# Hybrid decoder step: VectorE splits a weight slot before the rotary arithmetic, and later makes the low halves of the sample rows

## The chip, the cores and the metric

The kernel runs on one core of a Trainium2 chip. The metric is the device time of one execution in microseconds (us). Before the change the median of three runs is 1677.48 us (1677.35 to 1677.94). The profile is of one execution whose time was 1677.35 us; its instructions span 1675.8 us, and 1.55 us lie around the span.

The core has TensorE (PE, matrix products; PEld is its weight load), VectorE (DVE), ScalarE (ACT), GpSimd (POOL) and SyncE (SP, which issues the weight transfers). Each engine executes its own list of instructions in order, and they meet at semaphores.

## The reference, cut to what matters

One step of a two-layer decoder over 528 prompt tokens (16 meta tokens and 512) and 8 running sequences of 4 sample tokens, 560 columns in all. Each layer has four HGRN2 heads and four retention heads, an output projection, a layer norm, a convolutional feed-forward block and a second norm. What concerns the change is the retention head:

```python
q_r = rotary(heads(rq, RT_HEADS), pos)
k_r = rotary(heads(rk, RT_HEADS), pos) * (RT_DK ** -0.5)

def retention_block(s0, q, k, v):
    ...
    scores = jnp.einsum('bthk,bshk->bhts', q, k) * decay[None]
    o = jnp.einsum('bhts,bshv->bthv', scores, v) + jnp.einsum('bthk,bhkv->bthv', q, s0) * q_dec[...]
    s_new = jnp.exp(c * log_gamma)[...] * s0 + jnp.einsum('bshk,bshv->bhkv', k * k_dec[...], v)
    return s_new, o
```

For the running sequences `s0` is the stored state of each sequence, and `s_new` is written out.

## The kernel before, in words

**The big products.** All activations lie transposed, 128 rows of features by 560 columns of tokens. Each fp32 product is made of three fp16 products: the weights are split into a high half WH and a low half WL, the activations into XH and XL. ACT makes WH (L837) and DVE makes WL from it (`split_lo`, L1169, which waits for the semaphore `w_hi`). A weight unit of 128x2048 lies in one of two slots, 0 and 1; SP loads the next unit into a slot once `split_lo` has read the old one.

**The pass.** The projections of a head are four tiles: tile 0 and tile 1 from slot 0 (key and query), tile 2 and tile 3 from slot 1 (value and gate). Tiles 0 and 2 go to bank pair 0 of the accumulator ACC, tiles 1 and 3 to pair 1, so tile 3 cannot start before the query in pair 1 has been read. A tile has 8 steps of 6 matmuls (L517), and the 32 steps of a pass are the slots 0 to 31 of a table: while PE makes the projections of head p+1, the smaller matmuls of head p stand between its steps. For a retention head `RT_SLOTS` puts the transposes (L654, L660, L661) at 4 to 6, the five jobs of scores (L669) at 6 to 10, the prompt's final state (L679) at 12, the sample steps (L631) at 14 and 15, the output (L691, L637, L639) at 15 and 16, the centring of the output (L702) at 21 and 22 and the variance (L707, L708) at 29. PE, too, goes through this in the written order: a matmul that waits holds all behind it. Three passes of this kind in each layer are the body of a loop (p = 0, 1, 2), six in the program. The last head's small steps stand in the output projection, where no rotary arithmetic runs.

**The sample rows.** ACT copies the transposed keys and values of the sample tokens to KV3 (fp16) and KVF (fp32) and announces `tok_ready`. DVE makes the low half, KVF minus KV3, in `low_sample_rows` (two instructions of line L1219) and announces `kv_low`. POOL waits for `kv_low`, spreads the values over the sequences into VX (L424) and announces `vx_ready`. The first sample step of PE (L631) waits for `vx_ready`. DVE then adds its result to the decayed states (L1432 decays, L1328 adds).

**The rotary arithmetic.** `rotate` reads a tile out of ACC in three instructions (L1285, L1286, L1287), announces `acc_read`, and adds the two parts in a fourth (L1291). For the key it is called by `rt_key`, for the query by `rt_query`, whose L1291 also waits until the output of the head before has been made.

**ACT in a retention pass.** After the copies of the transposes ACT makes WH of slot 1, then copies the final state (L994) and, once the output of PE is complete, the output itself (L997, L998), and only then makes WH of slot 0 (L837).

**DVE in a retention pass**, as written: the scores' masks (L1421, L1424) with the low sample rows ahead of the fourth job, `split_lo` of slot 1, the key's `rotate`, the states, the query's `rotate`, `split_lo` of slot 0, two small copies (L1302, L1303), the gate (L1312) and the copies of the centred output (L1439), from which ACT makes the squares (L1003) that the variance needs.

Of the kernel before, what the change touches and what calls it, by code (L numbers as in the profile page):

```python
# [36 lines left out]
HEADS = 4  # L37
# [138 lines left out]
def hybrid_decoder_step(nc, x_prompt, x_sample, state_hgrn, state_ret, state_conv, meta_tokens, emb_ln_g, emb_ln_b,  # L176
# [23 lines left out]
    with ExitStack() as ctx:  # L200
# [106 lines left out]
        def halves(ap):  # L307
            return ap.rearrange("p (a n) -> p a n", a=2)
# [24 lines left out]
        def twice(t):  # L333

            return t[:, T:T + 2 * TS].rearrange("p (a t) -> p a t", a=2)
# [116 lines left out]
        def _(pe):  # L452
            mm = nc.tensor.matmul

            def job(scr, bank):

                _, free = scr.job(bank)
                pe.wait_ge(scr_read[bank], free)
# [705 lines left out]
        def _(dve):  # L1164
            tt, ts, stt = nc.vector.tensor_tensor, nc.vector.tensor_scalar, nc.vector.scalar_tensor_tensor

            def split_lo(s, j, width=UNIT):
                dve.wait_ge(w_hi[s], j + 1)
                stt(out=WL[:, s, 0:width], in0=stage[:, s, 0:width], scalar=W_SCALE, in1=WH[:, s, 0:width],  # L1169
                    op0=ALU.mult, op1=ALU.subtract).then_inc(w_lo[s], 1)  # L1170
# [44 lines left out]
            def low_sample_rows(hh):  # L1215

                dve.wait_ge(tok_ready, hh + 1)
                for n, rows_ in enumerate((slice(2 * TS, TS3), slice(TS, 2 * TS))):
                    tt(KV3[rows_, n, :], KVF[rows_, n, :], KV3[rows_, n, :], ALU.subtract)  # L1219
                dve.drain().then_inc(kv_low, 1)  # L1220

            def hg_gate(l, p, tile, low_rows=None):
                n = l * HEADS + p
                dve.wait_ge(acc_full, 1 + tile + 1)
                ts(halves(Fb[:, 0:T]), ACC[:, 0, :, 0:HALF], INV_W, CLAMP, ALU.mult, ALU.max).then_inc(acc_read[0], 1)
                dve.drain().then_inc(f_ready, 1)
                if low_rows is not None:
                    low_rows()

                dve.wait_ge(lnf_parts, n + 1)  # L1230
                tt(Fb[:, 0:T], Fb[:, 0:T], T2[:, 0:T], ALU.add).then_inc(f2_ready, 1)  # L1231
                tt(T3[:, 0:T], T3[:, 0:T], T2[:, 0:T], ALU.subtract)
                dve.drain()
                ts(T3[:, 0:T], T3[:, 0:T], LOG_F_MIN, None, ALU.max)
                dve.drain()

                nc.vector.tensor_tensor_scan(B[:, 0:T], keep, T3[:, 0:T], 0.0, ALU.mult, ALU.add)  # L1237
                dve.drain()

            def hg_query_clamp(l, p):  # L1240
                dve.wait_ge(acc_read[1], 1 + l * ACC_TILES + 2 * p + 1)
                ts(T1[:, 0:T], Q[:, 0:T], CLAMP, None, ALU.max).then_inc(q_clamped, 1)

            def hg_exponents(l, p):

                tt(T3[:, 0:TP].rearrange("p (c t) -> p c t", t=C), bcast(B[:, C - 1:TP:C], C),
                   B[:, 0:TP].rearrange("p (c t) -> p c t", t=C), ALU.subtract)
                tt(T3[:, TP:T].rearrange("p (b t) -> p b t", t=DEC_SEQ), bcast(B[:, TP + DEC_SEQ - 1:T:DEC_SEQ], DEC_SEQ),
                   B[:, TP:T].rearrange("p (b t) -> p b t", t=DEC_SEQ), ALU.subtract)
                for n, h in enumerate(LEVELS):  # L1250
                    tt(Z[:, n, :].rearrange("p (b t) -> p b t", t=2 * h), B[:, 0:TP].rearrange("p (b t) -> p b t", t=2 * h),  # L1251
                       bcast(B[:, h - 1:TP:2 * h], 2 * h), ALU.subtract)
                tt(DK[:, :].rearrange("p (b t) -> p b t", t=A), B[:, 0:TP].rearrange("p (b t) -> p b t", t=A),
                   bcast(B[:, AT:TP:A], A), ALU.subtract).then_inc(diff_ready, 1)
# [29 lines left out]
            def rotate(c, dst, before_write=None):  # L1284
                tt(halves(T1[0:64, 0:T]), ACC[64:P, c, :, 0:HALF], halves(sinT[64:P, :]), ALU.mult)  # L1285
                tt(halves(T1[64:P, 0:T]), ACC[0:64, c, :, 0:HALF], halves(sinT[0:64, :]), ALU.mult)  # L1286
                tt(halves(T2[:, 0:T]), ACC[:, c, :, 0:HALF], halves(cosT), ALU.mult).then_inc(acc_read[c], 1)  # L1287
                dve.drain()
                if before_write is not None:
                    dve.wait_ge(*before_write)  # L1290
                tt(dst[:, 0:T], T1[:, 0:T], T2[:, 0:T], ALU.add)  # L1291

            def rt_key(tile, keys_free=None):
                dve.wait_ge(acc_full, 1 + tile + 1)
                rotate(0, KE, keys_free)

            def rt_query(l, p, j, tile, mixed):
                dve.wait_ge(acc_full, 1 + tile + 1)
                rotate(1, QD, None if mixed is None else (ot_full, mixed))
                split_lo(0, j)  # L1300
                dve.drain()
                tt(QS[:, TP:T], QD[:, TP:T], tab[:, ds(cols["q_dec"][0] + p * TS, TS)], ALU.mult)  # L1302
                nc.vector.tensor_copy(twice(KE), KE[:, TP:T].unsqueeze(1).to_broadcast([P, 2, TS]))  # L1303
                dve.drain().then_inc(ew_ready, 1)

            def clamp_gate(hh):
                dve.wait_ge(g_raw, hh + 1)
                ts(R[:, :], G[:, 0:T], CLAMP, None, ALU.max).then_inc(g_clamped, 1)

            def out_gate(hh):  # L1310
                dve.wait_ge(g_sig, hh + 1)
                tt(G[:, 0:T], G[:, 0:T], R[:, :], ALU.mult).then_inc(g_ready, 1)  # L1312
                dve.drain()
# [96 lines left out]
            def rt_a(l, p, scr):  # L1410
                hh = l * 2 * HEADS + HEADS + p
                bank = 1
                for job in RT_JOBS:
                    if job is RT_JOBS[3]:
                        low_sample_rows(hh)
                    full, _ = scr.job(bank)
                    dve.wait_ge(scr_full, full)
                    for i, t0, t1, o in job:
                        r = P if i < 4 else TAIL
                        u, w = t0 - i * P, t1 - t0  # L1420
                        last = tt(PTR[0:r, RT_OFF[i] + u:RT_OFF[i] + u + w], SCR[0:r, bank, o:o + w],  # L1421
                                  tab[0:r, ds(decay_at + p * TP + u, w)], ALU.mult)
                    if job is RT_JOBS[-1]:
                        last = tt(PTSS[:, :], SCR[0:TS, bank, TAIL:TAIL + TS], tab[0:TS, ds(cols["mask_rt"][0] + p * TS, TS)], ALU.mult)  # L1424
                    last.then_inc(scr_read[bank], 1)
                    bank = 1 - bank
                dve.drain().then_inc(pts_ready, 1)
# [31 lines left out]
            def group(l, g, head, kind, stages=(None,) * 4, mixed=None, after_hgrn=False):  # L1459

                a, b, c, d, *steps = stages
                j, tile = l * SLOT_UNITS + g, l * TILES + 4 * g
                hh = l * 2 * HEADS + kind * HEADS + head
                if a is not None:
                    a()
                split_lo(1, j)
                hgrn_rows = (lambda: low_sample_rows(hh - 1)) if steps else None
                if kind == 0:
                    hg_gate(l, head, tile, hgrn_rows)
                    hg_query_clamp(l, head)  # L1470
                    if b is not None:
                        b()
                    hg_exponents(l, head)
                    if d is not None:
                        out_gate(hh - 1)
                    hg_query(l, head, j + 1, mixed, steps)
                else:
                    rt_key(tile, (tok_ready, hh) if after_hgrn else None)
                    if after_hgrn:
                        hgrn_rows()  # L1480
                    if b is not None:
                        b()
                    for step in steps:
                        step()
                    if steps:
                        out_gate(hh - 1)
                    rt_query(l, head, j + 1, tile + 1, mixed)
                if c is not None:
                    out_gate(hh - 1)
                    c()  # L1490
                if d is not None:
                    d()
                clamp_gate(hh)
# [48 lines left out]
            with dve.Fori(0, DEPTH) as l:  # L1542
# [8 lines left out]
                    group(l, p + HEADS + 1, p + 1, 1, rt_stages(l, p), ot0 + 2 + HEADS + 2 * p)  # L1551
                a, *others = rt_stages(l, HEADS - 1)
                a()
                out_gate((l + 1) * 2 * HEADS - 1)
                for stage_ in others:
                    stage_()
# [73 lines left out]
RT_JOBS = [[(0, 0, SPLIT, 0)], [(0, SPLIT, TP, 0)], [(1, P, TP, 0)],  # L1630
           [(2, 2 * P, TP, 0), (3, 3 * P, TP, TP - 2 * P)], [(4, 4 * P, TP, 0)]]
# [40 lines left out]
```

## Time and profile before

| what | value |
| --- | --- |
| median of three runs | 1677.48 us |
| the profiled execution | 1677.35 us |
| its span | 1675.8 us |
| PE busy (matmuls) | 1523.1 us, 91% |
| PEld busy | 1233.0 us, 74% |
| DVE busy | 915.6 us, 55% |
| ACT busy | 662.5 us, 40% |
| POOL busy | 154.4 us, 9% |
| mean granted TensorE clock | 0.945 of full speed |

PE is the engine that is busy longest, and the chain of waits that ends last runs along it for most of the span. A busy share is a mean over stages: in the loop passes of this change PE is nearly always busy, in the layer norms it stands. The granted clock has two levels, 1.0 (2.4 GHz) and 0.5 (1.2 GHz); at the lower one a matmul takes twice as long.

### The profile page before, as it was taken

The page shows a single profiled execution, that of the slowest core. Times are in us where ns is not written, and L with a number is a line of the kernel's source. Part 1 is how long each engine was busy: PE and PEld are TensorE (multiplying, and loading weights), DVE is VectorE, ACT ScalarE, POOL GpSimd, SP SyncE. Part 2 cuts the span into 40 slices and gives each one's busy share as a digit, 9 for nine tenths or more (in the row PEclk, how much of TensorE's full clock was granted, in tenths as well). Part 3 has the DMA queues.
Part 4 walks back from the last instruction along what each step waited for, and adds up shares of the span by engine and source line. Part 5 has one row for each costly group of instructions (what it writes and reads, how often), then busy time and mean ns, then how long its engine had stood idle before and what let it go on. Part 6 is the DMA issues. An engine that isn't in the chain of part 4 may idle for free.

```text
span 1675.8 us, 31447 instructions
## 1 busy us (share of the span) xinstructions
PE 1523.1 (91%) x12075; PEld 1233.0 (74%) x12075; DVE 915.6 (55%) x1437; ACT 662.5 (40%) x960; POOL 154.4 (9%) x126
## 2 busy tenths in 40 slices
PE   4699999999699999999867999999969999999994
PEld 3477788777488888788746778877757888887883
DVE  4767756535665555533276776555466555553334
ACT  3745533332543343412154553343236333342123
POOL 2111111110300000000031111111030000000003
PEclk8799999988899999999978999998889999999996
DMA  6133223222033223232321224322112322323321
GB/s 200 44 84 94 78 78 89 93 64 76 25 101 100 89 86 100 58 104 86 85 69 53 77 78 115 88 77 77 63 53 76 100 87 88 100 63 89 92 62 53
DMA packets 175035, 138.05 MB, mean 82 GB/s; under 512 B 5064, under 2 KB 169192, under 8 KB 174776
## 3 DMA queue, kind: packets, MB, share of 16 engines
q1 hardware_dynamic: 168192, 113.46, 22.9%
q0 software_dynamic: 5408, 18.60, 4.0%
q10 hardware_dynamic: 1372, 5.16, 0.9%
q8 instruction: 40, 0.66, 0.2%
q14 instruction: 23, 0.19, 0.0%
HBM read 125.12 MB, written 12.07 MB: 82 GB/s over the span
## 4 chain that ended last, share of the span: by engine, by line
PE 74%; DVE 12%; ACT 6%; issue 4%; DVEq 2%; ACTq 1%; DMA 1%; SPq 0%
PE ACC L517 63%; DVE WL L1169 1%; PE SCR L669 1%; PE OT L691 1%; DVE X L1209 1%; PE OT L639 1%; DVE Fb L1231 1%; DVE Z L1251 1%; ACT Z L899 1%; PE SCR L734 1%; PE SCR L552 1%; ACT WH L837 1%; DVE B L1237 1%; PE SCR L679 1%; DVE shared L1375 1%
## 5 line engine op out<-in xcount | busy, mean ns | idle before, releaser
L517 PE MATMUL ACC<-XH,WH 128*128 128x280 f16 x2432 | 498.2, 287 | 62.4 <-DVE XL L1212 44.0
L517 PE MATMUL ACC<-XL,WH 128*128 128x280 f16 x2432 | 497.8, 287 | 0.0
L517 PE MATMUL ACC<-XH,WL 128*128 128x280 f16 x2432 | 497.5, 287 | 0.0
L517 PEld LDWEIGHTS ACC<-XH,WH 128*128 128x128 f16 x2432 | 238.8, 101 | 126.0 <-DVE XL L1212 46.5
L1169 DVE SCALAR_TENSOR_TENSOR WL<-stage,WH 128x2048 f16<-128x2048 f32 (+1 forms) x116 | 246.3, 2123 | 147.2 <-ACT WH L837 137.3
L517 PEld LDWEIGHTS ACC<-XL,WH 128*128 128x128 f16 x2432 | 241.4, 99 | 56.5
L517 PEld LDWEIGHTS ACC<-XH,WL 128*128 128x128 f16 x2432 | 241.5, 99 | 56.1
L837 ACT ACTIVATE WH<-stage 128x2048 f16<-128x2048 f32 (+1 forms) x116 | 204.9, 1766 | 96.6 <-PE ACC L517 80.8
L517 PE MATMUL ACC<-shared,WH 128*128 128x280 f16 x1408 | 225.2, 283 | 0.4 <-issue 0.3
L517 PEld LDWEIGHTS ACC<-shared,WH 128*128 128x128 f16 x1408 | 137.6, 98 | 30.9 <-issue 0.9
L517 PE MATMUL ACC<-shared,WL 128*128 128x280 f16 x704 | 141.5, 283 | 0.0
L415 POOL TENSOR_TENSOR X<-X,T 128x560 f32<-128x560 f32 x40 | 65.3, 1664 | 424.9 <-ACT T L849 424.9
L844 ACT ACTIVATE E<-X 128x560 f32 (+1 forms) x32 | 21.5, 671 | 193.2 <-DVEq L1191 193.2
L517 PE MATMUL ACC<-OHL,WH 128*128 128x280 f16 x512 | 89.9, 302 | 6.0 <-DVE X L1189 6.0
L1189 DVE SCALAR_TENSOR_TENSOR X<-ACC,X 128x560 f32 (+1 forms) x32 | 23.7, 740 | 110.0 <-PE ACC L517 109.3
L1109 ACT ACTIVATE T<-ACC 128x560 f32<-128x560 f32 x44 | 28.1, 638 | 136.1 <-PE ACC L517 135.7
L517 PEld LDWEIGHTS ACC<-shared,WL 128*128 128x128 f16 x704 | 68.9, 98 | 15.0
L517 PEld LDWEIGHTS ACC<-OHL,WH 128*128 128x128 f16 x512 | 52.7, 105 | 22.6 <-DVE X L1189 7.0
L1598 DVE SCALAR_TENSOR_TENSOR Fb<-ACC,Fb 128x560 f32<-128x560 f32 x22 | 16.3, 742 | 91.7 <-PE ACC L517 91.7
L424 POOL TENSOR_TENSOR VX<-KV,tab 96x1024 f16<-96x1024 f16 x16 | 30.2, 1888 | 322.3 <-DVEq L1220 322.3
L1581 DVE COPY AS<-T 128x32 f32<-128x32 f32 x44 | 8.0, 182 | 90.1 <-ACTq L1112 89.6
L517 PE MATMUL ACC<-OHL,WL 128*128 128x280 f16 x256 | 55.4, 300 | 0.0
(245 smaller groups left out, 1765.2 us busy)
## 6 DMA issues: line engine op xcount, KB each, us to landing
stage<-in_w_in_dram SPq DMA_DIRECT2D x64, 512.0 KB, 5.2
stage<-in_w_a_dram SPq DMA_DIRECT2D x44, 512.0 KB, 4.4
stage<-in_w_b_dram SPq DMA_DIRECT2D x44, 512.0 KB, 4.5
stage<-in_w_down_dram SPq DMA_DIRECT2D x32, 384.0 KB, 3.3
stage<-in_w_down_dram SPq DMA_DIRECT2D x32, 320.0 KB, 3.6
out_dram<-shared POOLq DMA_DIRECT2D x16, 512.0 KB, 3.9
stage<-in_w_o_dram SPq DMA_DIRECT2D x16, 512.0 KB, 4.0
shared<-in_state_hgrn_dram POOLq DMA_DIRECT2D x8, 512.0 KB, 5.5
```

The costliest lines, as they stand in the source:

```text
L415: nc.gpsimd.tensor_tensor(X[:, m, :], X[:, m, :], MU[:, 0:T], ALU.subtract).then_inc(ln_sub, 1)
L424: nc.gpsimd.tensor_tensor(VX[:, :, :], KV3[:, 1:2, :].to_broadcast([TS3, DEC_BATCH, P]), bcast(seqm[0:TS3, :], P), ALU.mult).then_inc(vx_r ...
L517: last = mm(ACC[:, acc, h, 0:HALF], lhs, x[:, xk + k, h * HALF:(h + 1) * HALF], start=begin, stop=end)
L552: last = mm(SCR[0:left.shape[1], bank, c * C // 2:(c + 1) * C // 2], left, right, start=True, stop=True)
L639: last = mm(OT[:, 1, TP - SPLIT + DEC_SEQ * b:TP - SPLIT + DEC_SEQ * (b + 1)], S0b[:, b, :], qs[:, TP + DEC_SEQ * b:TP + DEC_SEQ * (b + 1) ...
L669: last = mm(SCR[0:rows_, bank, o:o + t1 - t0], KE[:, i * P:i * P + rows_], QD[:, t0:t1], start=True, stop=True)
L679: last = mm(SCR[:, 0, 0:P], KTOK[0:r, i * P:(i + 1) * P], VTOK[0:r, i * P:(i + 1) * P], start=(i == 0), stop=(i == 4))
L837: f(WH[:, s, 0:width], stage[:, s, 0:width], ACT.Copy, scale=W_SCALE).then_inc(w_hi[s], 1)
L844: f(SQT[:, 0:T], src, ACT.Square).then_inc(sq_ready, 1)
L1109: f(halves(AX[c][:, 2:2 + T]), ACC[:, c, :, 0:HALF], ACT.Copy, scale=INV_W)
L1169: stt(out=WL[:, s, 0:width], in0=stage[:, s, 0:width], scalar=W_SCALE, in1=WH[:, s, 0:width], op0=ALU.mult, op1=ALU.subtract).then_inc(w_l ...
L1189: stt(out=halves(row(m)), in0=ACC[:, c, :, 0:HALF], scalar=INV_W / ALPHA, in1=halves(row(m)), op0=ALU.mult, op1=ALU.add).then_inc(acc_read ...
```

## The change

It moves three calls on DVE and touches no other engine's list. In `rt_query` the split of slot 0 stands ahead of the query's `rotate`. `low_sample_rows` leaves the loop over the scores' jobs; for the three heads of the loop it stands behind the key's `rotate`, for the last head behind the scores.

```diff
             def rt_query(l, p, j, tile, mixed):
                 dve.wait_ge(acc_full, 1 + tile + 1)
+                split_lo(0, j)
                 rotate(1, QD, None if mixed is None else (ot_full, mixed))
-                split_lo(0, j)
                 dve.drain()
...
                 for job in RT_JOBS:
-                    if job is RT_JOBS[3]:
-                        low_sample_rows(hh)
                     full, _ = scr.job(bank)
...
                     if after_hgrn:
                         hgrn_rows()
+                    if c is not None:
+                        low_sample_rows(hh - 1)
                     if b is not None:
                         b()
...
                 a()
+                low_sample_rows((l + 1) * 2 * HEADS - 1)
                 out_gate((l + 1) * 2 * HEADS - 1)
```

DVE's list in the loop pass, from the third job of the scores to the decay of the states, before the change (KV is the pair of KV3 rows, `shared` here PTR and the states):

```order
L1421 TENSOR_TENSOR shared<-SCR,tab 128x400 [waits scr_full]
L1219 TENSOR_TENSOR KV<-KVF,KV 32x128 [waits tok_ready]
L1421 TENSOR_TENSOR shared<-SCR,tab 128x272 [waits scr_full]
L1421 TENSOR_TENSOR shared<-SCR,tab 16x16 [waits scr_full]
L1424 TENSOR_TENSOR PTSS<-SCR,tab 32x32
L1169 SCALAR_TENSOR_TENSOR WL<-stage,WH 128x2048 [waits w_hi1]
L1285 TENSOR_TENSOR T<-ACC,tab 64x560 [waits acc_full]
L1291 TENSOR_TENSOR KE<-T 128x560
L1432 TENSOR_SCALAR shared<-shared,tab 128x1024
```

The same stretch after the change (the lines below the removed one count two less):

```order
L1419 TENSOR_TENSOR shared<-SCR,tab 128x400 [waits scr_full]
L1419 TENSOR_TENSOR shared<-SCR,tab 128x272 [waits scr_full]
L1419 TENSOR_TENSOR shared<-SCR,tab 16x16 [waits scr_full]
L1422 TENSOR_TENSOR PTSS<-SCR,tab 32x32
L1169 SCALAR_TENSOR_TENSOR WL<-stage,WH 128x2048 [waits w_hi1]
L1285 TENSOR_TENSOR T<-ACC,tab 64x560 [waits acc_full]
L1291 TENSOR_TENSOR KE<-T 128x560
L1219 TENSOR_TENSOR KV<-KVF,KV 32x128 [waits tok_ready]
L1430 TENSOR_SCALAR shared<-shared,tab 128x1024
```

The low rows have moved behind the last two jobs of the scores, a split and the key's `rotate`.

DVE's list at the query of the same pass, as one piece of the difference (- before, + after):

```order
+L1168 REGISTER_ALU
+L1169 SCALAR_TENSOR_TENSOR WL<-stage,WH 128x2048
 L1285 TENSOR_TENSOR T<-ACC,tab 64x560
 L1286 TENSOR_TENSOR T<-ACC,tab 64x560
@@ -248,20 +250,17 @@
 L1290 ISA
 L1291 TENSOR_TENSOR QD<-T 128x560
-L1168 REGISTER_ALU
-L1169 SCALAR_TENSOR_TENSOR WL<-stage,WH 128x2048
```

The split of slot 0 now stands ahead of the instructions that empty accumulator pair 1. The lists of PE, ACT, POOL and SP are the same instruction for instruction.

## Rows read from the trace of the kernel before

**Rows 1.** The page's chain that ended last, by engine, share of the span.

```profile
PE 74%; DVE 12%; ACT 6%; issue 4%; DVEq 2%; ACTq 1%; DMA 1%; SPq 0%
```

**Rows 2.** Timeline of PE: start us, us, engine, line, operation [idle before <-releaser].

```profile
320.21 0.71 PE L669 MATMUL SCR<-QD,KE 128*128 128x264 f32 x2 [0.21 <-ACT KVF L983]
...
328.88 0.38 PE L631 MATMUL SCR<-VX,KV 96*128 96x512 f16 x1
...
333.79 1.95 PE L639 MATMUL OT<-QS,shared 128*128 128x4 f32 x16
...
347.51 0.61 PE L707 MATMUL OT<-shared,tab 128*128 128x264 f32 x2
```

**Rows 3.** Timeline of DVE in the same pass of the loop.

```profile
322.95 0.58 DVE L1219 TENSOR_TENSOR KV<-KVF,KV 32x128 f16<-32x128 f32 x2
323.77 0.66 DVE L1421 TENSOR_TENSOR shared<-SCR,tab 128x272 f32<-128x272 f32 x2 [0.23 <-PE SCR L669]
...
325.31 2.37 DVE L1169 SCALAR_TENSOR_TENSOR WL<-stage,WH 128x2048 f16<-128x2048 f32 x1 [0.29 <-issue]
...
330.06 0.74 DVE L1291 TENSOR_TENSOR KE<-T 128x560 f32<-128x560 f32 x1
330.71 0.75 DVE L1432 TENSOR_SCALAR shared<-shared,tab 128x1024 f32<-128x1024 f32 x1
...
333.11 0.74 DVE L1285 TENSOR_TENSOR T<-ACC,tab 64x560 f32<-64x560 f32 x1 [0.21 <-issue]
...
335.78 0.74 DVE L1291 TENSOR_TENSOR QD<-T 128x560 f32<-128x560 f32 x1 [0.42 <-PE OT L639]
338.69 2.29 DVE L1169 SCALAR_TENSOR_TENSOR WL<-stage,WH 128x2048 f16<-128x2048 f32 x1 [2.17 <-ACT WH L837]
...
342.61 0.81 DVE L1439 COPY shared<-SCR 128x264 f32<-128x264 f32 x2 [0.16 <-issue]
```

**Rows 4.** Timeline of POOL in the same pass.

```profile
323.64 1.89 POOL L424 TENSOR_TENSOR VX<-KV,tab 96x1024 f16<-96x1024 f16 x1 [11.24 <-DVEq L1220]
```

**Rows 5.** Timeline of ACT in the same pass.

```profile
336.07 0.41 ACT L998 ACTIVATE shared<-OT 128x296 f32<-128x296 f32 x1
336.75 1.91 ACT L837 ACTIVATE WH<-stage 128x2048 f16<-128x2048 f32 x1 [0.27 <-issue]
```

**Rows 6.** Timelines of DVE and POOL, first retention projections.

```profile
216.83 0.74 DVE L1291 TENSOR_TENSOR KE<-T 128x560 f32<-128x560 f32 x1 [0.44 <-ACTq L932]
217.58 0.58 DVE L1219 TENSOR_TENSOR KV<-KVF,KV 32x128 f16<-32x128 f32 x2
...
218.28 1.89 POOL L424 TENSOR_TENSOR VX<-KV,tab 96x1024 f16<-96x1024 f16 x1 [21.20 <-DVEq L1220]
```

**Rows 7.** Timelines of DVE and PE, last head, in the output projection.

```profile
364.79 0.74 DVE L1312 TENSOR_TENSOR G<-G,shared 128x560 f32<-128x560 f32 x1 [0.23 <-issue]
...
367.04 0.60 PE L631 MATMUL SCR<-VX,KV 96*128 96x512 f16 x2
```

**Rows 8.** The chain in order of time: start us, us, what.

```profile
335.74 5.27 PE ACC L517 x30
341.01 0.45 PE SCR L702 x2
...
342.17 0.50 PE SCR L702 x2
342.67 5.00 PE ACC L517 x42
```

**Rows 9.** Timeline of PE, behind two of its gaps.

```profile
82.29 0.65 PE L517 MATMUL ACC<-XH,WH 128*128 128x280 f16 x2 [8.18 <-DVE WL L1169]
...
393.81 0.80 PE L517 MATMUL ACC<-OHL,WH 128*128 128x280 f16 x4 [3.00 <-DVE X L1189]
```

**Rows 10.** Windows: stretch, us, PE busy, granted clock, DMA share, GB/s.

```profile
298.60:302.00 3.40, 3.40 (x17) 0.50 0.11 34
...
82.30:87.00 4.70, 4.70 (x31) 0.50 0.69 191
87.00:91.00 4.00, 4.00 (x45) 1.00 0.17 42
...
394.20:397.60 3.40, 3.40 (x17) 0.50 0.95 308
261.70:268.30 6.60, 6.60 (x54) 1.00 0.17 50
```

## The prediction

> **What bounds the kernel now.** I read the page's chain first. Three quarters of it is PE [rows 1], so a microsecond that DVE saves counts only where PE waits for it. The changed lines are all in the retention passes, so the next view was PE's timeline of one such pass, p = 2 of the first layer. Between 316 and 350 us PE has one gap, of 0.21 us, and it waits there for ACT's copies and not for DVE [rows 2]. In the other passes it is at most some tenths more. A pass is bound by PE's own work, and there is nothing for a reordering of DVE to win, except the clock. The question is only whether a step that moves later still comes before PE wants it.
>
> Then DVE's and POOL's timelines of the same pass, read side by side with PE's. The low sample rows start at 322.95 and VX starts on POOL at 323.64, 0.69 later, and takes 1.89, to 325.53 [rows 3, 4]. PE's first sample step starts at 328.88 without a wait [rows 2]. So the chain low rows, VX, sample step has 3.35 us of slack today.
>
> **The low sample rows of the loop passes.** They move behind the last two jobs of the scores, a split of 2.37 us and the key's four rotary instructions. None of these starts earlier for it: the fourth job of the scores waited 0.23 us for PE behind the low rows, so it starts at 323.77 with or without them [rows 3]. The key's last instruction ends at 330.06 + 0.74 = 330.80. The order "key's add, low rows, VX" exists already in the first retention projections: the add ends at 217.57, the low rows start at 217.58 and VX at 218.28 [rows 6]. That gives VX a start at 330.80 + 0.01 + 0.70 = 331.51 and an end at 333.40. With 0.1 us from there to PE (an estimate, the order of the 0.11 us between the low rows' end at 323.53 and VX at 323.64 [rows 3, 4]) the first sample step starts at 333.50 in place of 328.88. PE stands 4.6 us, and everything in its list waits with it: the second half of tile 1, the output, tiles 2 and 3. Nothing ahead of it can fill the gap, since PE goes in order. The slack of 3.35 us is overdrawn by a delay of 7.9 us of the low rows. Six passes: 6 x 4.6 = 27.6 us. Below this I see no way: DVE's stretch from 325.31 to 330.80 is closed but for hundredths. Above it there is one, the decay of the states, which now stands directly behind the low rows and starts with VX.
>
> On the decay: it takes 0.75 us for 1024 columns, where a sum of two fp32 operands takes 0.74 us for 560 [rows 3]. The Trainium skill (SBUF — State Buffer, section "SBUF: two separate sides") says that VectorE in a two-port mode and GpSimd take a shared port pair in turn, whoever starts first holding it for the whole instruction. By it VX would start up to 0.75 us later and the sum would be 4.5 us more. No run here shows the two side by side.
>
> **The last head.** Its low rows now stand behind the scores, where today the gate starts at 364.79 [rows 7]. VX would start 0.69 later, at 365.48, end at 367.37 and reach PE at 367.47; PE starts the step at 367.04 today. That is 0.43 us, twice, 0.9 us.
>
> **The split of slot 0 ahead of the query's rotate.** Its input WH comes late: ACT makes it behind the copies of the complete output, 336.75 to 338.66 [rows 5]. Today DVE empties accumulator pair 1 before that, from 333.11 on, and idles 2.17 us before the split [rows 3]. Now it idles with pair 1 full, splits from 338.69 to 340.98 and then rotates: three instructions of some 0.75 us end at 343.3. Measured from the end of PE's output, 335.74 [rows 8], pair 1 is free after 7.6 us. PE wants it for tile 3 after tile 2, 48 matmuls of 5.00 / 42 = 0.119 us, 5.7 us, and the two centrings, 0.45 and 0.50 us [rows 8]: 6.7 us at full clock (as at 261.70 to 268.30 [rows 10]). So PE waits 0.9 us in a pass where its clock is full there. Behind tile 3's start the variance is due 3.6 us later (five steps of 6 x 0.119). The fourth rotary instruction, the two copies and the gate follow the rotate, so the copies of the centred output end some 3.0 us later than today's 343.42 [rows 3], ACT's squares likewise, at 347.3, against a variance that PE would reach at 335.74 + 7.6 + 3.6 = 346.9: another 0.4 us. Together 1.3 us. Where the clock is low for 3.4 us behind the output, as in this pass (30 matmuls take 5.27 instead of 3.57 us, 1.70 lost [rows 8]), PE comes 1.7 us later and neither wait arises. I take 1.3 us in half of the six passes, 3.9 us; bounds 0 and 7.8 us. The first retention projections have this order too. There WH of slot 0 is made well ahead of the output and the query's last instruction waits for PE anyway, so I count nothing; the bound below is also nothing, since no engine waits for the split there. SP may load slot 0 earlier there, which is hidden behind a whole pass.
>
> **The clock.** A gap of 4.6 us is new, and PE's clock falls in gaps. Behind the one of 8.18 us PE runs at 0.5 until 87.0, 4.7 us [rows 9, 10], which loses 2.35 us; behind the one of 3.00 us it runs at 0.5 for 3.4 us, which loses 1.7 us [rows 9, 10]. I take 2.0 us for a gap of 4.6. Today four of the six passes have one low stretch of 3.4 us behind the 16 tiny matmuls of L639 (298.60 is one [rows 10]), a mean of 1.1 us per pass. If this stretch stays in half of the cases at 1.2 us, the new clock bill is 2.0 + 0.6 and the net 1.5 us per pass, 9 us. Bounds: 0 (the gap's stretch takes the place of today's) and 3.4 us net per pass, 20 us.
>
> **The sum.** 27.6 + 0.9 + 3.9 + 9 = 41.4 us on the profiled execution of 1677.35 (span 1675.8 and 1.55 around it), which is 0.13 below the median: 1718.8 us, 2.5% slower.
>
> **Rivals.**
> *The clock bill is nothing and the query's wait is covered.* Only the stall is paid: 1677.35 + 28.5 = 1705.9 us. For it: the low stretches last 3.4 us whether the gap or the tiny matmuls cause them, and one may replace the other. Against: those behind longer gaps lasted longer.
> *The clock bill is full.* 3.4 us net in each pass, which also covers the query's wait: 1718.8 + 11.4 - 3.9 = 1726.3 us. For it: behind the restart come the fp32 output and the tiny matmuls, the work behind which the clock falls today.
> *POOL is held by the decay.* VX begins 0.75 us later in six passes: 1718.8 + 4.5 = 1723.3 us. For it: both start within a tenth of a microsecond. Against: VX started first would hold DVE instead, whose next instruction waits for PE anyway.
> *Not slower.* PE's sample step has slack that I do not see, because DVE's stretch ahead of the low rows moves up by more than 4.6 us once they are gone. Then PE's passes shift against the clock and up to four low stretches of 1.7 us vanish: 1677.35 - 6.8 = 1670.6 us. It decides when VX ends by 328.8. Against it: the split and the key's rotate alone fill 325.31 to 330.80, and the split needs the scores' masks in front of it in the list.
>
> **How the numbers follow.** Forecast 0.53, full clock bill 0.16, POOL held 0.14, no clock bill 0.13, not slower 0.04. The range runs from just below the case without a clock bill (1705.9) to above the two heavier ones together (1726.3 + 4.5 = 1730.8), with 5 us for the upper bound of the query's wait: 1703 to 1736; the forecast alone would be 1711 to 1727. A measurement of this kernel tells about 0.2%, 3.4 us, from no change. Only the last rival, and failures of the kind that the change has no effect, lie on the other side: faster 0.02, same 0.02, slower 0.96.
>
> **What would show it.** In each of six loop passes PE's L631 has an idle time of 4.4 to 5.4 us, released by POOL's VX, and the low rows start right behind the key's L1291. The last head's L631 shifts by less than 1 us. L517 at tile 3 waits for DVE's L1287 by about 1 us in passes with full clock. The granted clock falls to 0.5 around each new gap. ACT's L837 of slot 0 stands the same distance behind PE's output as today, with DVE's split directly behind it and then L1285. The prediction is wrong if L631 shows no wait, if the wait is released by anything but VX, or if the passes grow by less than 4 us each.

## The result and the profile after

The changed kernel takes 1718.84 us in the median (1717.11 to 1719.08, four runs), the kernel before in the same comparison 1677.71 us (1677.35 to 1678.58). The ratio is 1.0242 with a 95% interval of 1.0225 to 1.0260: 2.4% slower, where 1718.8 us were forecast. The profiled execution took 1719.24 us and its instructions span 1717.7 us, 41.9 us more than before. PE is busy for 1528.8 us (89%), DVE for 928.1 (54%), ACT for 662.2 (39%), POOL for 154.8 (9%), and the mean granted clock is 0.943. The page's chain by engine, which answers [rows 1]:

```profile
PE 62%; DVE 13%; issue 12%; ACT 7%; DVEq 3%; POOL 1%; ACTq 1%; DMA 1%; POOLq 0%; SPq 0%
```

PE's share of the chain falls from 74% to 62%, and POOL, which was absent, is in it. The page does not say where. The waits of PE do (who waited for whom, us in total, times, longest us):

```profile
PE SCR L631 <- POOL VX L424: 27.2, 8, 4.4
...
PE ACC L517 <- DVE T L1287: 5.3, 6, 0.9
...
PE OT L707 <- ACT shared L1003: 2.4, 6, 0.4
```

All three of these rows are new. Eight waits for VX are six of 4.4 us in the loop passes and two of 0.4 us at the last heads.

One pass of the changed kernel (p = 1 of the first layer) in PE's timeline, to be read against [rows 2]:

```profile
304.29 0.40 PE L517 MATMUL ACC<-XH,WL 128*128 128x280 f16 x2
309.09 0.60 PE L631 MATMUL SCR<-VX,KV 96*128 96x512 f16 x1 [4.39 <-POOL VX L424]
...
324.55 0.40 PE L517 MATMUL ACC<-XH,WL 128*128 128x280 f16 x2
325.84 0.41 PE L517 MATMUL ACC<-XH,WH 128*128 128x280 f16 x2 [0.89 <-DVE T L1287]
...
329.99 0.71 PE L707 MATMUL OT<-shared,tab 128*128 128x264 f32 x2 [0.39 <-ACT shared L1003]
```

The same pass on DVE and on POOL, against [rows 3, 4]:

```profile
305.62 0.74 DVE L1291 TENSOR_TENSOR KE<-T 128x560 f32<-128x560 f32 x1
306.38 0.58 DVE L1219 TENSOR_TENSOR KV<-KVF,KV 32x128 f16<-32x128 f32 x2
307.41 2.10 DVE L1430 TENSOR_SCALAR shared<-shared,tab 128x1024 f32<-128x1024 f32 x1 [0.46 <-issue]
...
321.22 2.29 DVE L1169 SCALAR_TENSOR_TENSOR WL<-stage,WH 128x2048 f16<-128x2048 f32 x1 [8.98 <-ACT WH L837]
...
325.05 0.74 DVE L1287 TENSOR_TENSOR T<-ACC,tab 128x560 f32<-128x560 f32 x1
```

```profile
307.07 1.89 POOL L424 TENSOR_TENSOR VX<-KV,tab 96x1024 f16<-96x1024 f16 x1 [19.02 <-DVEq L1220]
```

The reader is to see three things. The key's add, the low rows and VX follow one another without a hole, and PE's step starts 0.13 us behind VX (307.07 + 1.89 = 308.96). An idle time in brackets is a little less than what the wait costs, since a matmul's modelled end lies behind the start of its follower: from one start to the next it is 4.80 us in place of 0.24 (328.64 to 328.88 in the pass of [rows 2]), so the stall costs 4.56 us. By the same count the wait at tile 3 costs 1.29 - 0.24 = 1.05 us and the one at the variance 0.56 us. And DVE idles 8.98 us in front of the split, because it now waits there for ACT with accumulator pair 1 full.

**Where the 41.9 us are.** PE executes L639, the 16 tiny matmuls, once in each pass, so its starts cut the span at the same place of the program in both kernels.

| stretch | before, us | after, us | difference |
| --- | --- | --- | --- |
| start to L639 of the last HGRN2 head, layer 1 | 229.7 | 234.2 | +4.5 |
| retention heads, layer 1 | 141.6 | 161.6 | +20.0 |
| from there to the last HGRN2 head, layer 2 | 667.2 | 668.3 | +1.1 |
| retention heads, layer 2 | 141.7 | 161.3 | +19.6 |
| to the end | 495.7 | 492.4 | -3.3 |

In the first row 4.4 of the 4.5 us are there already at the first L639, 114.0 us before and 118.4 after, ahead of any instruction that the change moved; the first of these, a split, stands at 229.07 us. A window of the profile (stretch, us, PE busy, granted clock, DMA share, GB/s) shows it, here of the changed kernel; before, the granted clock is 1.00 there, as in the row 87.00:91.00 of [rows 10]:

```profile
87.00:95.60 8.60, 8.60 (x51) 0.51 0.17 43
```

The first matmuls of the layer run at 0.5 until some 95.6 us, and until 87.0 in the profiled execution of before. Both sorts occur in the kernels whose lists are those of before up to the retention heads: of the 14 profiles of this study, one of each kernel, the L639 of the first row stands at 229 to 231 us in nine and at 234 to 235 us in five. So some 4.5 us of the difference of these two profiles are a draw of the execution and not of the change. In the last row the changed kernel has less low clock: 9.6 us lost against 13.4, counted as PE's busy time in windows of 1 us times one minus the granted clock.

### The profile page after: what moved, and what is told of

Its sections match the earlier page's. It is cut to its first block, busy times and chain, and to the rows that moved or that the text cites. A ratio compares the mean times of both kernels' runs of the same rounds, so it can differ in the third digit from the quotient of the medians.

```text
span 1717.7 us, 31439 instructions
## 1 busy us (share of the span) xinstructions
PE 1528.8 (89%) x12075; PEld 1234.8 (72%) x12075; DVE 928.1 (54%) x1437; ACT 662.2 (39%) x960; POOL 154.8 (9%) x126
## 4 chain that ended last, share of the span: by engine, by line
PE 62%; DVE 13%; issue 12%; ACT 7%; DVEq 3%; POOL 1%; ACTq 1%; DMA 1%; POOLq 0%; SPq 0%
PE ACC L517 53%; DVE WL L1169 2%; PE OT L691 2%; ACT WH L837 1%; DVE X L1209 1%; PE OT L639 1%; DVE Fb L1231 1%; POOL VX L424 1%; DVE Z L1251 1%; ACT Z L899 1%; PE SCR L552 1%; PE SCR L734 1%; DVE B L1237 1%; DVE shared L1375 1%; DMA shared<-in_x_prompt_dram 1%
## 5 line engine op out<-in xcount | busy, mean ns | idle before, releaser
L415 POOL TENSOR_TENSOR X<-X,T 128x560 f32<-128x560 f32 x40 | 65.2, 1664 | 420.4 <-ACT T L849 420.4
```

Source lines behind the costliest of these rows:

```text
L415: nc.gpsimd.tensor_tensor(X[:, m, :], X[:, m, :], MU[:, 0:T], ALU.subtract).then_inc(ln_sub, 1)
```

## The experiments

The interval behind each median is that of its ratio to the kernel before, which took 1677.3 to 1677.9 us in the median of each comparison (single runs 1671.7 to 1679.5).

**Only the low rows** (`low_rows_only`). The changed kernel with one line put back:

```diff
                 dve.wait_ge(acc_full, 1 + tile + 1)
-                split_lo(0, j)
                 rotate(1, QD, None if mixed is None else (ot_full, mixed))
+                split_lo(0, j)
```

> The changed kernel with the split of slot 0 put back behind the query's rotate; only the low sample rows stay late. Theory (the stall on VX, the clock and the query's wait are three separate terms): PE's first sample step still waits 4.4 us for POOL in each of six passes, PE's waits of 0.9 us at tile 3 (released by L1287) and of 0.4 us at the variance are gone, and the time is 7.7 us below the changed kernel: 1711 us (1706 to 1716). Rival (the split's order is what costs, the low rows only their place in the list): no more than 1690 us.

Measured: 1714.69 us, ratio 1.0228 (1.0205 to 1.0251). PE waits 27.2 us for VX, as in the changed kernel, and no row of its waits names L1287 or L1003. So nearly all of the slowdown comes with the low rows, and the split's order has the two small waits. That it is 4.1 us faster than the changed kernel, and not 7.7, is the clock: it takes 19.5 us in the retention heads of both layers, 13.5 in the changed kernel.

**Only the split** (`split_only`). The kernel before with the first hunk of the change alone.

> The kernel before with only the split of slot 0 put ahead of the query's rotate. Theory: no wait for VX; PE waits at tile 3 (0.9 us) and at the variance (0.4 us) only in passes whose clock is full behind the output; four of six had a low clock there, so 2.6 us more, 1680 us, and at most 7.8 us more if the low stretches fall elsewhere (1677 to 1686). Rival (the order costs most of the 41 us): above 1695 us.

Measured: 1678.7 us, ratio 1.0021 (1.0006 to 1.0037), 0.2% slower, which is hardly to be told from no change in the median. But four of its ten executions took 1683.3 to 1685.2 us, where none of the kernel before took more than 1679.5. The waits of PE at tile 3:

```profile
PE ACC L517 <- DVE T L1287: 4.5, 5, 0.9
```

Those at the variance (L707, released by L1003) are 2.5 us in all, five too. The waits come in five of the six passes, not in two; in the sixth the clock is low behind the output and PE waits for neither. They cost about what the low clock behind the output took: from L639 to L639 the loop's passes are 38.0 us long, all alike, where before they are 36.2 and 37.9, and the clock takes 3.4 us in the retention heads in place of 13.0. The time is the same, the cause another.

**PE's step later** (`late_steps`). The changed kernel, DVE's list as it is:

```diff
-RT_SLOTS = ([4, 5, 6], [6, 7, 8, 9, 10], [12], [14, 15], [15, 16], [21, 22], [29])
+RT_SLOTS = ([4, 5, 6], [6, 7, 8, 9, 10], [12], [17, 18], [15, 16], [21, 22], [29])
```

> The changed kernel with PE's two sample steps moved from slots 14 and 15 to 17 and 18, behind the output; DVE's list stays as changed. Theory (PE stands only because its list reaches the sample step before VX is there): the wait for VX is gone, with the low stretches that followed it; of the query's waits some 0.9 us per pass stay: 1683 us (1677 to 1690). Rival (DVE's work or POOL held by the decay is what slows the pass): the passes stay 6 us longer each and the time above 1705 us.

Measured: 1676.42 us, ratio 1.0005 (0.9989 to 1.0021): the whole 41 us are gone, a little below what was expected. Six of the ten executions took 1675.2 to 1676.9 us and four 1680.9 to 1684.6; the profiled one is of the second sort, and its retention heads take 284.6 us in place of 322.9. No row of PE's waits names VX. Those of the query stay: 2.3 us in six waits at the variance, and at tile 3

```profile
PE ACC L517 <- DVE T L1287: 2.6, 6, 0.5
```

DVE and POOL do the same work in the same order as in the changed kernel. The 41 us were not their time, but come from the place in PE's list at which PE asks for VX.

**WH of slot 0 early** (`early_wh`). The changed kernel with ACT's `split_hi(0, ...)` moved in the retention passes from behind the copies of the output to behind the copy of the final state:

```diff
                 act.drain().then_inc(fin_ready, 1)
+                if split is not None:
+                    split()
                 act.wait_ge(ot_full, l * OT_LAYER + 2 + HEADS + 2 * p)
```

> The changed kernel with ACT making WH of slot 0 before it waits for PE's output, not behind the copies of it. Theory (the query's wait comes from a late WH, which holds DVE with pair 1 full): the waits at tile 3 and at the variance vanish, the wait for VX stays at 4.4 us: 7.7 us below the changed kernel, 1711 us (1706 to 1716). Rival (DVE simply has too much to do there): the waits stay and the time is 1718 us.

Measured: 1714.5 us, ratio 1.0222 (1.0199 to 1.0246). The waits at tile 3 and at the variance are gone, that for VX is 27.2 us as before, so the late WH is their cause. The saving is 4.3 us and not 7.7. In the two profiles the retention heads shrink by only 1.8 us, from 322.9 to 321.1, since the clock takes 22.5 us there in place of 13.5; 4.9 us more lie at the start, where the two executions differ by their draw. What the edit itself saves is by these profiles nearer to 2 us than to 4. The expectation took the waits off and let the clock be.

**The rows ahead of the key's rotate** (`rows_before_key`). The changed kernel with the split put back and this:

```diff
+                    if c is not None:
+                        low_sample_rows(hh - 1)
                     rt_key(tile, (tok_ready, hh) if after_hgrn else None)
                     if after_hgrn:
                         hgrn_rows()
-                    if c is not None:
-                        low_sample_rows(hh - 1)
```

> The low sample rows of the loop passes stand behind the split of slot 1 but ahead of the key's rotate; the split of slot 0 is as before; the last head's rows as in the change. Theory (a wait that grows one for one with the delay of the rows once 3.35 us of slack are used up): the rows start at 327.7 of the pass in place of 322.95, VX ends at 330.3, the sample step waits 1.4 us; six passes 8.4 us, the last head 0.9 us, and up to 1.7 us of clock in some passes: 1690 us (1684 to 1698). Rival (any move of the rows out of the scores costs the whole stall): 1711 us.

Measured: 1675.51 us, ratio 0.9992 (0.9976 to 1.0007). The time is a miss, the wait is as expected: 8.6 us for VX in all, 1.3 at the longest. Where the clock is full a pass is 37.65 us long, 1.44 more than the 36.21 of before. But of the 13.0 us that the low clock took in the retention heads 4.8 are left, and that pays for the waits. I had added a clock bill to the wait, and it had to be taken off.

**The rows directly behind the scores** (`rows_after_scores`). The kernel before, the rows of the loop passes after the fifth job of the scores and ahead of the split of slot 1, those of the last head as in the change:

```diff
                 for job in RT_JOBS:
-                    if job is RT_JOBS[3]:
-                        low_sample_rows(hh)
...
                 if a is not None:
                     a()
+                if kind == 1 and c is not None:
+                    low_sample_rows(hh - 1)
                 split_lo(1, j)
```

> The low sample rows of the loop passes directly behind the scores, ahead of the split of slot 1; the split of slot 0 as before; the last head's rows as in the change. Theory: the rows start 2.4 us later than before, inside the slack of 3.35 us, so no wait for VX in the passes; only the last heads cost 0.9 us: 1678.4 us (1676 to 1681). Rival (the cost is in the move itself): above 1690 us.

Measured: 1670.47 us, ratio 0.9954 (0.9937 to 0.9970), 0.5% faster than before and outside the expected range. No pass waits for VX, as expected. There is a wait that was not: PE waits 0.6 us in each pass, at tile 2, for the key's rotate. The split in front of the rotate now runs beside VX and takes 3.89 us, where it took 2.37 when it started late in VX's time [rows 3]. This is so in each of the six passes and in both kernels that follow:

```profile
PE OT L691 <- DVE T L1287: 3.7, 6, 0.6
...
290.04 1.89 POOL L424 TENSOR_TENSOR VX<-KV,tab 96x1024 f16<-96x1024 f16 x1 [13.57 <-DVEq L1220]
...
290.19 3.89 DVE L1169 SCALAR_TENSOR_TENSOR WL<-stage,WH 128x2048 f16<-128x2048 f32 x1 [0.27 <-issue]
```

The rotate starts 1.17 us behind PE's first sample step (294.11 against 292.94); before, it started 1.17 us ahead of it (327.71 against 328.88). Of these 2.3 us 1.5 are the longer split. The expectation had priced VX and not what VX does to the split. A pass is 37.1 us long, 0.9 more than one of before with full clock. What is gained is again clock: over the whole span the low clock takes 40.5 us of PE's busy time, 55.2 before. This was repeated, in more rounds and also without the last head's move:

> The kernel with the low rows of the loop passes behind the scores, once more and in more rounds. If the 0.5% is a property of the kernel: 1669 to 1673 us. If it was the draw of the executions: spread over 1671 to 1679 us, as the kernel before.

> The kernel before with one difference: in the loop passes the low sample rows stand directly behind the scores. The last head's rows are as before. Theory (the 0.5% of the kernel with this move and the last head's rows moved come from where the clock's low stretches fall in the passes): 1670 us again (1668 to 1674), with fewer low stretches in the six passes than the four of before. Rival (the gain was that of a lucky start, no property of the order): 1677 us.

Measured: 1671.39 us, ratio 0.9972 (0.9959 to 0.9985), and 1672.99 us, ratio 0.9975 (0.9964 to 0.9986). The gain holds in three comparisons, 0.25 to 0.5%; the low clock takes 41.9 and 46.3 us. It is the one order in this study that is faster than both kernels beyond its interval. Whether the wait of 0.6 us ahead of the output keeps the clock from falling, or the shift of all that follows it, was not separated.

**Only the last head** (`last_head_only`).

```diff
-                    if job is RT_JOBS[3]:
+                    if job is RT_JOBS[3] and not last_head:
                         low_sample_rows(hh)
...
                 a()
+                low_sample_rows((l + 1) * 2 * HEADS - 1)
```

> The kernel before with only the last head's low sample rows moved behind its scores. Theory: 0.4 us of wait at its first sample step in each layer, 0.9 us in all, below what a measurement tells: 1678.4 us (1675 to 1681). Rival: another clock stretch in the output projection, 1.7 us each.

Measured: 1678.67 us, ratio 1.0009 (0.9999 to 1.0019), with two waits for VX of 0.4 us. As expected, and too small to tell from nothing.

**The split first and WH early, low rows as before** (`early_wh_split`).

> The kernel before with the split of slot 0 ahead of the query's rotate and ACT making WH of slot 0 before it waits for PE's output; the low rows as before. Theory: no wait of PE in the passes but the 0.2 us for ACT's copies; PE bounds them, so the time is that of the kernel before within the shifts of the clock, 1677.5 us (1673 to 1681). Rival (DVE's freer stretch behind the output helps the chain behind the variance): 3 us faster or more.

Measured: 1678.2 us, ratio 1.0004 (0.9995 to 1.0014). The split's new place costs nothing once WH is early, and it gains nothing either: PE had no wait to lose in these passes.

**The gap filled** (`gap_filled`). The changed kernel with matmuls on PE ahead of the first sample step, in the loop passes:

```diff
+                if n == 0 and fill is not None:
+                    pe.wait_ge(ot_read, fill)
+                    for i in range(36):
+                        mm(OT[:, i % 2, 0:HALF], WH[:, 0, 0:P], XH[:, 0, 0:HALF], start=True, stop=True)
                 if n == 0:
```

> The changed kernel with 36 more fp16 matmuls of 280 columns on PE ahead of the first sample step of each of the six loop passes; their result is overwritten by the output and used by nothing. They fill the gap. Theory (the stall of 4.4 us and the clock behind it are separate terms): the wait for VX shrinks to under 0.5 us, the pass keeps the stall's length, the low stretch of the clock behind the gap is gone, and the time is that of the changed kernel less some 7 to 13 us of clock: 1709 us (1704 to 1714). Rival (the low stretches come from the tiny matmuls and the fp32 output and not from the gap): 1719 us.

Measured: 1709.17 us, ratio 1.0184 (1.0164 to 1.0204), 9.7 us below the changed kernel. PE's timeline of a pass (L631 is here the line of the filling matmuls, L635 the sample step):

```profile
259.70 4.45 PE L631 MATMUL OT<-XH,WH 128*128 128x280 f16 x36
264.27 0.39 PE L635 MATMUL SCR<-VX,KV 96*128 96x512 f16 x1
```

The step follows without a wait, and the pass has the same length of stall, now busy. Its length is 42.47 us, which is 36.21 + 4.56 + 1.05 + 0.56 = 42.38 and 0.1: the pass of before at full clock, the stall and the two waits of the query. The changed kernel's passes are 44.8 and 44.1 us long, so the clock behind an idle gap adds some 2 us to each. The low clock takes 3.4 us in the retention heads instead of 13.5. These 3.4 us are one stretch behind the output in each layer (granted clock low from 314.4 to 317.8 in the first), and there PE waits at neither tile 3 nor the variance, in a pass of the same length, 42.46 us. So a low stretch behind the output and the query's two waits replace each other, as the prediction had it.

**The decay first** (`decay_first`). The changed kernel with the low rows of the loop passes behind the decay of the states:

```diff
                 decay_states(hh, lambda: ts(SN[:, :], S0[:, :], tab[:, ds(cols["gamma4"][0] + p, 1)], None, ALU.mult))
+                if not isinstance(p, int):
+                    low_sample_rows(hh)
                 add_sample_steps(scr, (1, 0))
```

> The changed kernel with the decay of the states ahead of the low sample rows in the loop passes (in the change it stands behind them). Theory (DVE's stretch ahead of the rows sets VX one for one, and beside VX the decay takes 2.10 us because POOL came first): the wait for VX grows by 0.75 to 0.9 us to some 5.2 us, six times 5 us, 1724 us (1719 to 1729), and the decay takes 0.75 us. Rival (the decay was long for another reason): it stays at 2.1 us, and VX is 2.2 us later.

Measured: 1719.51 us, ratio 1.0250 (1.0234 to 1.0266), at the lower edge of what was expected. The wait for VX is 31.6 us in all, 5.1 us at the longest, 0.7 more than in the changed kernel. The decay:

```profile
261.64 0.75 DVE L1430 TENSOR_SCALAR shared<-shared,tab 128x1024 f32<-128x1024 f32 x1
262.46 0.58 DVE L1219 TENSOR_TENSOR KV<-KVF,KV 32x128 f16<-32x128 f32 x2
```

It takes 0.75 us when POOL is still idle, and 2.10 us in each of the six loop passes of the changed kernel, where VX has started 0.34 us earlier. So POOL holds DVE, and VX is not delayed: in the changed kernel it starts 0.11 us behind the low rows (306.96 to 307.07), and it takes 1.89 us in every pass of every kernel.

## Why the prediction was right, and where its steps were not

- **The place and the releaser.** Right. PE stands at L631 in six passes, released by VX, and the low rows follow the key's add. The experiment `late_steps` shows that this place is the cause: 41 us go with two numbers of PE's table, DVE's list unchanged.
- **The stall, 4.6 us a pass, 27.6 in all.** Right: 4.56 from start to start. The model behind it, that VX follows the rows one for one once the slack is gone, holds at five places of the rows: no wait in the scores and directly behind them, 1.3 us ahead of the key's rotate, 4.4 behind it, 5.1 behind the decay.
- **The last heads, 0.9 us.** Right: two idle times of 0.41 and 0.44 us.
- **The query's wait.** The mechanism is right (`early_wh` removes it), the size is not. The term was 1.3 us in half of the passes, 3.9 us, with the bound at 7.8. It is 1.05 + 0.56 = 1.6 us and comes in all six passes, 9.7 us. The step that failed is the half: I let the low clock behind the output stay in half of the passes, and in the changed kernel it stayed in none. Where it did stay, in one pass of `split_only` and in two of `gap_filled`, it covered both waits, so the substitution was right and only its share was not. Windows of the changed kernel:

```profile
307.20:314.00 6.80, 4.91 (x20) 3.46 (x21) 3.48 (x3) 0.00 (x0) 3.33 (x3) 0.51 0.26 67
...
314.00:325.00 11.00, 10.95 (x83) 8.96 (x80) 3.74 (x3) 4.51 (x6) 0.00 (x0) 1.00 0.18 49
```

  (The columns are PE, PEld, DVE, ACT and POOL busy, the granted clock, DMA share and GB/s.) In the third pass of each layer the low stretch is shorter, 354.8 to 358.3 in the first. The clock is low from inside the gap or just behind it to before the tiny matmuls, and full behind them, where before it is low [rows 8].
- **The clock, 9 us net.** Too high. Behind the new gaps the low clock takes 13.5 us of the six passes, where 12 were put for the gaps and 3.6 for what stays behind the output; the four stretches of before took 6.8. That is 6.7 net in the passes in place of 9. And the prediction did not look at the last head, where [rows 7] stand: there the clock was low for 6.8 us in each layer before, 6.2 us lost in both together, and it is full after. Over the retention heads of both layers the low clock takes 13.0 us before and 13.5 after, so its net term is 0.5 us, not 9.
- **The sum.** 27.4 + 0.9 + 9.7 + 0.5 = 38.5 us of the 39.6 us that the retention heads grew; 1.1 us are not accounted for. They lie nearly all between L639 of p = 2 and L639 of the last head, which come 2.1 and 2.3 us closer where these terms make 2.8 and 2.7. The forecast of 41.4 us lies on the measured difference of the medians, 41.1, because two terms were mis-sized in opposite senses (5.8 too low, 8.5 too high) and the two profiles differ by some 2 us outside the passes. That it hit within a microsecond is luck; that it lies in the right 10 us is not.
- **The rivals.** "POOL held by the decay" is refuted by VX's start, 0.11 us behind the low rows, and its 1.89 us; the rival named the other side of the same mechanism in its own "against", which is what happens: the decay takes 2.10 us. Its harm is nil, as DVE's next instruction waits for PE until 309.73 anyway. The Trainium skill (SBUF — State Buffer, section "SBUF: two separate sides") says that whoever starts first has the shared port pair for the whole instruction. The traces agree in both orders, nearly to the size. Behind a started VX the decay ends 0.55 us after VX does, where alone it takes 0.75. The order "DVE first" is not in `decay_first`, whose decay ends before VX starts, but it was in the trace of the kernel before: the GpSimd product of line L415 at 34.23 us, started 0.57 us behind a split of 2.29 us, takes 2.94 us, and the shortest of its form take 1.36. So the prediction could have read there, from other instructions, what it left open for the decay. "Clock bill nothing and the query's wait covered", 1705.9 us, had one half right, the clock, and one wrong, the query's wait. "Full clock bill" is refuted by the 13.5 us, and "not slower" by the stall.

## What to carry to other kernels

Before moving a small instruction on one engine, write down what it releases on the next two engines, and read the slack at the last of them: here 3.35 us between VX's end and the step that needs it, against a delay of 7.9 us. A step that PE meets in a fixed list stalls all of its work, and here moving that step (two numbers of a table) took back all of the 41 us. If an instruction of GpSimd moves, look at what VectorE then runs beside it: here the decay, the gate or the split of slot 1 became 1.3 to 1.7 us longer. Where a low stretch of TensorE's clock costs as much as a wait, effects of a few microseconds do not add: take the clock from the profile of each version, not as a fixed bill on top.

## What the runs showed of the hardware that was not expected

A wait of about a microsecond on PE was free here. `split_only` and the kernel with the rows behind the scores make nearly every pass 1.8 and 0.9 us longer than one of before at full clock, and are 0.2% slower and 0.25 to 0.5% faster in the median. In both the granted clock stays at 1.0 in most places where it was 0.5 before (3.4 and 3.2 us taken by the low clock in the retention heads, against 13.0). The kernel before has a spread of its own, single executions of 1671.7 to 1679.5 us; those below 1674 us have a mean granted clock of 0.946 to 0.951, those above 1676 us 0.945 or 0.946. The start takes 4.5 us more in five of the 14 profiles, each of another kernel.

DVE's fp32 multiplication of 1024 columns by a scalar, 0.75 us alone, took 2.10 us when it started 0.34 us behind a GpSimd product of 1.89 us; the GpSimd product was not slowed. Beside the same product the split of 128x2048 took 3.89 us in place of 2.29, and the gate of the last head (L1312) 2.48 us in place of 0.74. Not every VectorE instruction was held: the three rotary instructions that read one of their two operands out of ACC took 0.74, 0.73 and 0.74 us beside it in `rows_before_key`, as long as alone.
